# Input matrices of a state-space mixer worked in quarters on GpSimd, and norm pieces interleaved with weight splits

## The edit

On GpSimd each of the 18 instructions of `times_a` becomes four, on four of the sixteen inputs each (128 x 256 elements); the count of steps goes from 72 to 126. The load of `bT` moves from the middle of the powers to ahead of all of them. At the start of the second block VectorE and ScalarE each split unit q of the next chunk next to piece q of the norm (ScalarE before its squares, VectorE after its two scalings), so the usual four splits of `steps` are left out there; VectorE's wait for three small loads moves into `small_forget`.

```diff
@@ -78,7 +78,7 @@
 S5_B = 16
 S5_HP = S5_PAIRS // 2
 S5_BASE = S5_STEPS + 6
-S5_TURNED = 18 + 54
+S5_TURNED = 72 + 54
 S5_CHOSEN = S5_TURNED + 8
 S5_CLEAR = S5_CHOSEN + 1
 S5_POWERS = [S5_BASE + 25, S5_BASE + 53]
@@ -746,14 +746,16 @@
                 pool.wait_ge(s5_step, S5_STEPS)
                 pool.dma_start(bb_dram, sb_bb[:]).then_inc(s5_out, 16)
                 pool.dma_start(g_dram[:, S5_L - 1], sb_bb[:]).then_inc(s5_out, 16)
-                wide = [P, S5_C, S5_P]
+                wide = [P, S5_C // 4, S5_P]
                 ar, ai = sv[:, 19].unsqueeze(1).broadcast_to(wide), sv[:, 12].unsqueeze(1).broadcast_to(wide)
 
                 def times_a(dst, src):
                     for r in range(2):
-                        link(nc.gpsimd.tensor_tensor(sb_t2[:], ar, src[:, :, r], ALU.mult))
-                        link(nc.gpsimd.tensor_tensor(dst[:, :, r], ai, src[:, :, 1 - r], ALU.mult))
-                        link(nc.gpsimd.tensor_tensor(dst[:, :, r], sb_t2[:], dst[:, :, r], ALU.add if r else ALU.subtract))
+                        for i in range(4):
+                            c = slice(4 * i, 4 * i + 4)
+                            link(nc.gpsimd.tensor_tensor(sb_t2[:, c], ar, src[:, c, r], ALU.mult))
+                            link(nc.gpsimd.tensor_tensor(dst[:, c, r], ai, src[:, c, 1 - r], ALU.mult))
+                            link(nc.gpsimd.tensor_tensor(dst[:, c, r], sb_t2[:, c], dst[:, c, r], ALU.add if r else ALU.subtract))
 
                 times_a(gA, sb_bb)
                 pool.dma_start(g_dram[:, 2], gA[:]).then_inc(g_out[2], 16)
@@ -764,6 +766,10 @@
                 times_a(gA, sb_bb)
                 pool.dma_start(g_dram[:, 0], gA[:]).then_inc(g_out[0], 16)
                 pool.wait_ge(g_out[1], 16)
+                pool.wait_ge(s5_back, 18)
+                for r in range(2):
+                    for twice in range(2):
+                        pool.dma_start(bT[:, r, :, twice], bb_dram.rearrange("(k e) c r s -> r (e c) k s", e=8)[r]).then_inc(s5_bin, 16)
 
                 e0 = srs[:, 1:3]
                 flip = 0
@@ -798,11 +804,6 @@
                         link(nc.gpsimd.tensor_tensor(new[:, 1], tb[:, 0], ta[:, 1], ALU.add))
                         if a == 0 or lvl < 2:
                             squared()
-                    if a == 0:
-                        pool.wait_ge(s5_back, 18)
-                        for r in range(2):
-                            for twice in range(2):
-                                pool.dma_start(bT[:, r, :, twice], bb_dram.rearrange("(k e) c r s -> r (e c) k s", e=8)[r]).then_inc(s5_bin, 16)
                 assert n[0] == S5_TURNED, n[0]
                 pool.dma_start(p_dram, powr[:]).then_inc(powr_out, 16)
                 link(nc.gpsimd.memset(bpad[:, S5_HP:], 0.0))
@@ -1738,7 +1739,7 @@
                     n = LC if small else NW
                     nc.scalar.copy(wH[:, j % SPLIT, :, 0:n], raw[:, j % RAW, :, 0:n]).then_inc(high_done, 1)
 
-            def steps(n, evac, turned=None, small=None, entered=False):
+            def steps(n, evac, turned=None, small=None, entered=False, ahead=False):
 
                 c0 = t.chunk
                 for k in range(n):
@@ -1748,7 +1749,8 @@
                         t.extra = 16 * UNITS // RAW
                     if turned is not None and k:
                         turned(k - 1)
-                    split(c0 + k + 1, 0, k + 1 == small)
+                    if k or not ahead:
+                        split(c0 + k + 1, 0, k + 1 == small)
                     evac(k)
                 t.chunk += n
 
@@ -2152,6 +2154,7 @@
             lead_ends(added)
             t.norm += 1
             for q in range(QT):
+                split(t.chunk + 1, 0, units=(q,))
                 act.wait_ge(x2_done, MT * (q + 1))
                 lead_square(q)
             lead_root()
@@ -2224,7 +2227,7 @@
                     act.wait_ge(acc_free, 2 * (f0 + 16 + n) + 6)
                     act.dma_start(gates[n // 4][:, :, (n % 4) * NW:(n % 4 + 1) * NW], stg[:, c % 2]).then_inc(gate_out[c % 2], 16)
 
-            steps(9, second_out, turned=second_turned, small=4, entered=True)
+            steps(9, second_out, turned=second_turned, small=4, entered=True, ahead=True)
             t.group += 8
 
             def fox_exp(i):
@@ -2993,16 +2997,17 @@
                 for m in range(MT):
                     x = X[:, m, cols]
                     nc.vector.scalar_tensor_tensor(x, x, rstd[:, m:m + 1], gain[:, cols], ALU.mult, ALU.mult).then_inc(x2_done, 1)
+                split(t.chunk + 1, 0, units=(q,))
             nc.vector.tensor_copy(rboth, rstd).then_inc(scale_own, 1)
             t.norm += 1
             lead_rstd()
             dve.wait_ge(rstd_done, t.norm)
             nc.vector.tensor_tensor(rboth, rboth, rstd, ALU.mult).then_inc(scale_done, 1)
             c0, f0 = t.chunk, t.fill
-            dve.wait_ge(f_in, 48)
 
             def small_forget():
 
+                dve.wait_ge(f_in, 48)
                 for m in range(MT):
                     dve.wait_ge(f_act, FACT["lo", m])
                     FDVE.mark(f_dve, nc.vector.tensor_tensor(lf[:, 0, m], lo[:, m, 0:F_HEADS], fbias[:], ALU.add), "bias", m)
@@ -3053,7 +3058,7 @@
                 nc.vector.tensor_tensor(o, o, stg[:, c % 2], ALU.add).then_inc(shift_out, 2)
 
             nc.vector.memset(prev[0:1, 0], 0.0).then_inc(shift_out, 1)
-            steps(9, lambda c: None, turned=second_turned, small=4, entered=True)
+            steps(9, lambda c: None, turned=second_turned, small=4, entered=True, ahead=True)
             t.fill += 24
             t.group += 8
 
```

## What the kernel has to compute

```python
# first block, S5 mixer: discretised input matrices (128 groups, 64 states, 16 inputs a group)
bb_re = coef_re[..., None] * br - coef_im[..., None] * bim
bb_im = coef_re[..., None] * bim + coef_im[..., None] * br
# x_t = a * x_{t-1} + bb u_t  over 256 tokens (complex a), y = Re(c x); y + d*h; gelu; GLU
...
# end of the first block, start of the second
x = rmsnorm(x, norm_final)
h = rmsnorm(x, norm_gain_2)
u = h @ w_in_2          # 12,488 columns, taken in chunks of 512
```

## Baseline

| what | value |
|---|---|
| time, median of 3 runs | 3045.92 us (3045.36 to 3047.9) |
| the profiled execution | 3045.94 us, span 3043.9 us |
| TensorE busy, chain that ended last | 98% of the span, 91% of the chain |
| VectorE, ScalarE, GpSimd busy | 60%, 45%, 11% |
| stage 536 to 596 us: TensorE busy, matmuls, granted clock | 55.64 of 60 us, 233, 0.94 |
| same stage: VectorE, GpSimd busy | 59.62, 57.80 of 60 us |
| stage 656 to 700 us: TensorE busy, matmuls, granted clock | 44.00 of 44 us, 211, 1.00 |
| VectorE's split `wL<-raw,wH`, mean of 968 | 1275 ns |

### Profiler output for the unedited kernel

How to read it: one execution, slowest core, us unless ns; L and a number is a source line. 1 busy time by engine, 2 the same in 40 slices (tenths; PEclk the granted TensorE clock), 3 DMA queues, 4 the chain that set the end, 5 groups by cost and what they waited for, 6 DMA issues and landing times.

```text
span 3043.9 us, 45964 instructions
## 1 busy us (share of the span) xinstructions
PE 2970.3 (98%) x17935; PEld 2468.6 (81%) x17935; DVE 1820.8 (60%) x2046; ACT 1380.9 (45%) x1900; POOL 337.8 (11%) x367
## 2 busy tenths in 40 slices
PE   9999999999999997999999999999999999998899
PEld 7888788788888886888888888888788887878787
DVE  5555657955766666555555555556544666666765
ACT  5555544343443447444434444444544445650244
POOL 2000010950000766200000000000000000000000
PEclk9999999999999997999999999999999999999999
DMA  6555475675667886566666565665666668660264
GB/s 229 173 171 171 152 210 198 223 232 182 191 204 224 241 261 192 163 190 212 186 194 188 190 188 187 193 187 182 183 180 193 183 197 247 186 202 10 99 221 166
DMA packets 300806, 576.82 MB, mean 190 GB/s; under 512 B 21417, under 2 KB 40105, under 8 KB 298945
## 3 DMA queue, kind: packets, MB, share of 16 engines
q1 hardware_dynamic: 284400, 521.27, 55.5%
q0 software_dynamic: 10992, 43.07, 4.9%
q10 hardware_dynamic: 5218, 9.68, 0.9%
HBM read 546.18 MB, written 21.50 MB: 186 GB/s over the span
## 4 chain that ended last, share of the span: by engine, by line
PE 91%; DVE 5%; ACT 2%; issue 1%; DMA 1%; POOL 0%; ACTq 0%; DVEq 0%; POOLq 0%; SPq 0%
PE acc L960 26%; PE acc L967 26%; PE acc L961 26%; PE tp L975 2%; DVE wL L2415 2%; PE acc L1681 1%; PE acc L1674 1%; PE acc L1675 1%; PE tp L1584 1%; PE acc L1582 1%; DMA raw<-in_mlp_w_dram 1%; PE wk L1260 0%; PE acc L1275 0%; ACT wH L1739 0%; PE acc L1276 0%
## 5 line engine op out<-in xcount | busy, mean ns | idle before, releaser
L2415 DVE TENSOR_TENSOR wL<-raw,wH 128x1024 fp32r<-128x1024 f32 (+1 forms) x968 | 1225.5, 1275 | 1089.0 <-ACT wH L1739 1086.9
L1739 ACT CAST wH<-raw 128x1024 fp32r<-128x1024 f32 (+1 forms) x968 | 1009.2, 1046 | 1382.1 <-PE acc L967 1172.5
L960 PE MATMUL acc<-wH,xH 128*128 128x512 f32 (+1 forms) x2208 | 867.4, 393 | 4.3 <-ACT wH L1739 3.3
L961 PE MATMUL acc<-wH,xL 128*128 128x512 f32 (+1 forms) x2208 | 856.3, 388 | 0.0
L967 PE MATMUL acc<-wL,xH 128*128 128x512 f32 (+1 forms) x2208 | 588.4, 388 | 1.6 <-DVE wL L2415 1.6
L960 PE MATMUL acc<-wH,hH 128*128 128x512 f32 x1472 | 577.9, 393 | 1.9 <-DVE hL L2469 1.9
L961 PE MATMUL acc<-wH,hL 128*128 128x512 f32 x1472 | 574.6, 390 | 0.0
L960 PEld LDWEIGHTS acc<-wH,xH 128*128 128x128 f32 x2208 | 415.4, 188 | 93.7 <-issue 7.3
L967 PEld LDWEIGHTS acc<-wL,xH 128*128 128x128 f32 x2208 | 413.2, 188 | 87.7 <-DVE wL L2415 2.4
L961 PEld LDWEIGHTS acc<-wH,xL 128*128 128x128 f32 x2208 | 415.7, 188 | 82.4 <-issue 0.5
L967 PE MATMUL acc<-wL,hH 128*128 128x512 f32 x1472 | 396.1, 391 | 5.3 <-DVE wL L2415 5.2
(11 more groups left out here) (512 smaller groups left out, 2214.7 us busy)
## 6 DMA issues: line engine op xcount, KB each, us to landing
raw<-in_mlp_w_dram SPq DMA_DIRECT2D x512, 512.0 KB, 3.8
raw<-in_w_in_dram SPq DMA_DIRECT2D x192, 512.0 KB, 3.9
raw<-in_a_w_in_dram SPq DMA_DIRECT2D x96, 512.0 KB, 3.8
raw<-in_b_w_glu_dram SPq DMA_DIRECT2D x64, 512.0 KB, 3.7
raw<-in_a_w_out_dram SPq DMA_DIRECT2D x32, 512.0 KB, 3.7
raw<-in_w_out_dram SPq DMA_DIRECT2D x32, 512.0 KB, 4.3
raw<-in_w_proj_fox_dram SPq DMA_DIRECT2D x16, 512.0 KB, 5.3
raw<-in_w_proj_rwkv_dram SPq DMA_DIRECT2D x16, 512.0 KB, 4.7
```

What stands on the lines that cost most here:

```text
L960: nc.tensor.matmul(bank, aH[:, k, rows], wH[:, j % SPLIT, u, 0:n], start=k == 0, stop=False)
L961: nc.tensor.matmul(bank, aL[:, k, rows], wH[:, j % SPLIT, u, 0:n], start=False, stop=False)
L1739: nc.scalar.copy(wH[:, j % SPLIT, :, 0:n], raw[:, j % RAW, :, 0:n]).then_inc(high_done, 1)
L2415: nc.vector.tensor_tensor(wL[:, j % SPLIT, :, 0:n], raw[:, j % RAW, :, 0:n], wH[:, j % SPLIT, :, 0:n].bitcast(F32), ALU.subtract).then_inc ...
```

## Forecast, written ahead of the run

The prediction took TensorE to bound the kernel and summed -7 (first MLP), -3 (second block), +11 (wait for `bpad`) and +1 (clock) to about +2 us: 3047.5 us, range 3036 to 3057.

## Timing with the edit

The kernel needs nearly the same time, 0.28% less.

The changed kernel takes 3037.12 us (median of 7, 3034.9 to 3044.26) against 3045.92 us: the ratio is 0.9972, 95% interval 0.9962 to 0.9982. It is 0.28% faster, where about +2 us had been forecast. The profiled execution of the changed kernel is its slowest, 3044.26 us (span 3042.5 us), so its trace is read by stages and not by its end.

What follows compares the result with a forecast made beforehand.

Steps and rivals of the forecast that it cites:

- GpSimd's longer chain: First MLP: 72 quarters and some 38 splits need about 97 us against 58, so `bpad` clears near 689 us, not 655.5.
- the collision and its cure: VectorE's splits, 536 to 596 us: beside quarters a split takes at most 1.9 us, under a unit's 2.72, instead of 3.31.
- the strict alternation: First MLP, 536 to 596 us: a split beside a whole GpSimd step takes 1.22 plus about 2.05 us.
- what the collision cost: TensorE, 536 to 596 us: at 0.227 us a matmul, 233 matmuls are some 7 us short, all taken off.
- The give-back: VectorE waits for `bpad` before its weight splits; TensorE loses about 11 us there, perhaps 1 to 3 more by the clock.
- the case that `bpad` is clear before 678 us: GpSimd clears `bpad` early enough, nothing is given back, time about 3036 us; chance of faster overall 0.30.
- the second block: At its start, early splits remove TensorE's 2.2 us wait for wH and perhaps one behind it: 3 us gained.

## Looking back

### Why the prediction was wrong

The kernel before lost time in the first MLP because VectorE's weight splits and GpSimd's steps of 1024 elements held each other up, and in front of the second block because ScalarE and VectorE finished a norm before splitting the next weights. The change removes both; the prediction expected that GpSimd's longer chain would take all of the gain back, +2 us in sum, and the kernel became 0.28% faster (ratio 0.9972, interval 0.9962 to 0.9982; 3037.12 us against 3045.92).

**The main cause of the gain.** It has two shares, and the larger one is the new order of norm pieces and splits in front of the second block. With this order alone the kernel took 0.9977 of the time before (0.9966 to 0.9987, about 7 us less); in every profiled kernel that has this order, the stretch from the first norm piece to the first shifted block is 220.4 us, against 224.8 and 225.1 without it, so 4.4 us of it are shown at their place. The first part mostly cancels itself. With the quarters and the early load alone it took 0.9992 (0.9983 to 1.0001, about 2 to 3 us less). In the trace 10.3 us are won there up to the first turning of the input matrices, and 8.5 us are lost again before the first kernel products, because VectorE stands 13.6 us at a wait for the clearing of `bpad` by GpSimd and TensorE runs out of split weights.

**Right: the collision and its cure.** A split took 3.31 us beside GpSimd steps of 3.27 us, and 1.23 to 1.81 beside quarters. The rule was the strict alternation read from the trace before: a split waits for one GpSimd step. With halves a split took 2.11 us, between the two, and TensorE still had no wait there. The Trainium skill's page "SBUF — State Buffer", section "Who interferes with whom", says that a VectorE instruction with two SBUF inputs contends with a GpSimd instruction that reads SBUF; the trace agrees (3.31 us against 1.22). The same section says that a VectorE instruction with at most one SBUF input, outside the two-port modes, does not contend; the additions to X, which read PSUM, one SBUF tile and one factor per row, agree: two of them took 1.41 us beside whole steps and beside quarters, and 1.40 with GpSimd idle.

**Too small: what the collision cost.** 7 us were taken off, by the matmuls missing in one stage of 60 us; TensorE came to the turning 10.3 us earlier. All 233 matmuls of the stage were priced at 0.227 us, but 16 of them were short turning products; at the 0.216 us of the changed kernel's stage (278 in 60 us) the 45 missing ones are 9.7 us. The stage ended at 596 us, and a last wait of 1.33 us, up to 596.9 us, lay mostly outside it.

**Right in kind, wrong in size: the step that failed.** This is the price of GpSimd's longer chain. The prediction put 72 quarters at 0.75 us and added the whole 1.22 us of some 38 splits between them, 97 us (these terms make 100), and the clearing of `bpad` at 689 us. The quarters took 0.74 us free, but only 32 of them were held up, by 0.95 us each on average and not by 1.22: 91.4 us in all, gaps and two stores included. The steps from there to the clearing took 53.3 us where they had taken 60.8, and `bpad` was clear at 680.7 us. The price of being held up stood in the trace before: GpSimd's first whole step, which began ahead of the first split, took 2.41 us and the next 3.27, and a small step took 1.19 us beside a split and 0.32 without, 0.86 and 0.87 more:

```profile
536.46 2.41 POOL L754 TENSOR_TENSOR sb_t<-sv,sb_bb 128x1024 f32<-128x1024 f32 x1
538.95 3.27 POOL L755 TENSOR_TENSOR gA<-sv,sb_bb 128x1024 f32<-128x1024 f32 x1
...
597.19 1.19 POOL L777 TENSOR_TENSOR ptmp<-srs 128x64 f32<-128x64 f32 x1
...
601.44 0.32 POOL L777 TENSOR_TENSOR ptmp<-epow 128x64 f32<-128x64 f32 x1
```

VectorE asked for `bpad` at 667.2 us, so it waited 13.6 us, where the forecast (asked at 677.9 us less 7, cleared at 689) makes 18, and TensorE waited 5.7 us in place of 11. Some 2.8 us more were lost behind the wait, about 2.5 of them by the lower clock (0.92 in the stage), so that 8.5 us were given back in place of 12. In the prediction's sum -10.3, -4.4 and +8.5 us stand in place of -7, -3 and +12: -6.2 and not +2. The give-back is the largest miss, 3.5 us, with 3.3 of the collision and 1.4 of the second block beside it; with any one of the three put right alone the sum stays between -1.5 and +0.6. The prediction also named 3036 us, for the case that `bpad` is clear before 678 us and nothing is given back. The 3037.12 us lie near that by luck: it was clear at 680.7 us, and 8.5 us were given back.

With TensorE's turning and VectorE's copies moved one product later the wait vanished, TensorE was 8.1 us earlier behind it, and the kernel took 0.9950 of the time before (0.9938 to 0.9962); with steps of 512 elements (halves), whose chain clears `bpad` at 665 us, it took 0.9951 (0.9939 to 0.9963). So the late clearing is what holds the gain back; no wait behind it took its place (one of 0.2 us with the copies moved).

**Too small: the second block.** 3 us were forecast, 4.4 us are seen in the stage. The second wait there was not only a matter of late splits: before, VectorE stood 3.96 us at a wait for three small parameter loads ahead of its first split, and TensorE 1.6 us behind that:

```profile
2155.94 0.48 DVE L3055 MEMSET prev<- 1x512 f32 x1 [3.96 <-DMA fbias<-in_fox_forget_bias_dram]
```

The change moves that wait to where the parameters are used. Splits and moved wait were not tried apart.

**What stays open.** The two shares timed alone sum to about 9 to 10 us, the stages show 6.2 (10.3 - 8.5 + 4.4), and the whole change measured 8.8 with an interval of 5.5 to 11.6. The difference lies within the intervals and was not traced to a stage. The early load of the turned matrix was not tried by itself.

### What to carry to other kernels

When two engines hold each other up, cutting the helper's instructions shortens the other's waits but lengthens the helper's chain, so look for what waits for the end of that chain: here halves cleared both (a split of 2.1 us fits a unit of 2.7), and quarters gave most of it back. Price a collision by held-up minus free instructions of the same shape in the trace, not by the whole length of the partner (here 0.86 to 0.95 us beside splits of 1.22). A wait that stands early in an in-order queue holds up all work behind it (here 13.6 us of VectorE and 5.7 us of TensorE), so move it to where its data is used.

### What the runs showed that was not expected

The clock of TensorE in the state-space scan differs from profile to profile, though no kernel here changes the scan. In the stage from 1140 to 1250 us it was granted 0.81 in the profiled run of the changed kernel and 0.88 in that with halves:

```profile
1140.00:1250.00 110.00, 92.53 (x1498) 79.92 (x1497) 71.69 (x122) 67.81 (x220) 66.08 (x57) 0.81 0.55 169
```

```profile
1140.00:1250.00 110.00, 96.49 (x1539) 82.79 (x1540) 74.08 (x123) 71.44 (x222) 65.87 (x57) 0.88 0.59 174
```

The scan's products began over 69.2 us in the changed kernel and over 62.8 us with halves:

```profile
L1261 PE MATMUL wk<-ut,gt x512: 218/218/366, 1157.2 to 1226.4; 64*64 64x64 f32 x171
```

```profile
L1261 PE MATMUL wk<-ut,gt x512: 218/218/364, 1147.9 to 1210.7; 64*64 64x64 f32 x171
```

From the first scan product to the first norm piece of the second block the changed kernel needed 987.4 us (1157.2 to 2144.6) and the one with halves 981.6 us (1147.9 to 2129.5). What sets the clock there was not traced. Seven executions of the changed kernel alone lie between 3034.9 us, at a mean granted clock of 0.991, and 3044.26 us, at 0.988. Such differences are as large as the changes studied here, so single executions cannot rank them, and stages are compared between fixed instructions.
